# x handed over transposed, and the large weights as contiguous slabs, in a hybrid decoder layer on eight cores

### What does this kernel compute?

```python
proj = jnp.einsum('btd,de->bte', x, w_in).astype(F32)          # 2048 -> 8200 columns
rq, rk, rv, rg, mq, mk, mv, mo, mi, mf = jnp.split(proj, SPLITS, axis=-1)
ret_o, S_new = retention(rotary(rq), rotary(rk) * Dh**-0.5, rv, S_ret)   # chunks of 128 tokens
ret_o = head_norm(ret_o, ret_gn_w) * jax.nn.silu(rg)
ig = mi + bg[:4]
lf = jax.nn.log_sigmoid(mf + bg[4:])
h, C_new, n_new, m_new = mlstm(mq, mk * Dh**-0.5, mv, ig, lf, C, n, m)
m_o = head_norm(h, mlstm_gn_w) * jax.nn.sigmoid(mo)
mix = jnp.einsum('bte,ed->btd', jnp.concatenate([ret_o, m_o], axis=-1), w_out)
x1 = layer_norm(DEEPNORM_ALPHA * x + mix, ln1_g, ln1_b)
ff = jnp.square(jax.nn.relu(x1 @ w_ff1)) @ w_ff2
pe = (p @ w_pe) * jax.nn.sigmoid(x1 @ w_pe_gate)
x2 = layer_norm(DEEPNORM_ALPHA * x1 + ff + pe, ln2_g, ln2_b)
```

### What does the change do?

x comes in twice more, as `xt_own` and `xt_pre`, with features already on the first axis (made outside the device program), and is loaded by four casting DMAs per pass straight into XT, in blocks of 8 feature tiles by 512 tokens, and one more for the sample tokens. The transposes, their copies and the two buffers are gone. w_in, w_out, w_ff1, w_ff2 and w_pe_gate are handed over in the order in which the kernel reads them, so that each load is one contiguous run per partition. The gate columns are an input of their own. The residual x (`x_own`) is still loaded row-major before the output projection.

```diff
-    x_own = din("x_own", [1024, D]); x_pre = din("x_pre", [1024, D]); x_smp = din("x_smp", [16, D])
+    x_own = din("x_own", [1024, D]); x_smp = din("x_smp", [16, D])
+    xt_own = din("xt_own", [128, 16, TOK]); xt_pre = din("xt_pre", [128, 16, 1024])
...
-    w_in = din("w_in", [D, 8200]); w_out = din("w_out", [D, D]); w_ff1 = din("w_ff1", [D, 8192])
-    w_ff2 = din("w_ff2", [8192, D]); w_pe = din("w_pe", [256, D]); w_pg = din("w_pe_gate", [D, D])
+    w_in = din("w_in", [32, 128, 16 * 256]); w_gt = din("w_gt", [128, 16 * 8]); w_out = din("w_out", [4, 128, 16 * 512])
+    w_ff1 = din("w_ff1", [64, 128, 16 * 128]); w_ff2 = din("w_ff2", [8, 4, 128, 8 * 512])
+    w_pe = din("w_pe", [256, D]); w_pg = din("w_pe_gate", [8, 128, 16 * 256])
...
-    def load_w(c0, ncols=256):
+    def load_w(c0):
         s = st["wr"]; st["wr"] = (s + 1) % 4
-        P.dma("pool", WR[s][:, :, 0:ncols], w_in_v[:, :, c0:c0 + ncols], w=["WR%d" % s], sem="WR%d" % s, cost=9.0)
+        P.dma("pool", WR[s][:].rearrange("p a b -> p (a b)"), w_in[c0 // 256], w=["WR%d" % s], sem="WR%d" % s, cost=9.0)
...
-    def build_xt(src, ntiles, smp_src=None):
-        jobs = [(src[tt * 128:(tt + 1) * 128, :], 128, tt) for tt in range(ntiles)]
...
-            xin = XIN[i % 2]; xk = "XIN%d" % (i % 2)
-            P.dma("pool", xin[0:np_, :], sap, w=[xk], sem=xk, cost=5.5)
...
-                        ins = e.transpose(psb[:, q * 128:q * 128 + np_], xin[0:np_, dt * 128:(dt + 1) * 128], IDB[0:np_, 0:np_])
...
-                copy_op(ev_eng(), out, inn, r=[pk], w=["XT%d_%d" % (tt, g)])
+    def load_xt(src, with_sample):
+        for b in range(2):
+            for g in range(2):
+                dts, ts = slice(g * 8, (g + 1) * 8), slice(b * 512, (b + 1) * 512)
+                P.dma("pool", XT[:, dts, ts], src[:, dts, ts], w=["XT%d_%d" % (b, g)], sem="XT%d_%d" % (b, g), cost=9.0)
+        if with_sample:
+            P.dma("pool", XT[:, :, 1024:TOK], src[:, :, 1024:TOK], w=["XT2_0", "XT2_1"], sem="XT2")
...
-    build_xt(x_pre, 8)
-    P.dma("sp", CS[:, :, 0:1024], cs_pre_d, w=["CS", "XIN0", "XIN1"], sem="CS")
+    P.dma("sp", CS[:, :, 0:1024], cs_pre_d, w=["CS"], sem="CS")
+    load_xt(xt_pre, False)
...
-    build_xt(x_own, 8, x_smp)
-    P.dma("sp", CS[:], cs_own_d, w=["CS", "XIN0", "XIN1"], sem="CS")
+    load_xt(xt_own, True)
+    P.dma("sp", CS[:], cs_own_d, w=["CS"], sem="CS")
...
-            P.dma("pool", ring[s][:, 0:nk, :], wv[:, :, cb * 512:(cb + 1) * 512], w=["%s%d" % (rname, s)], sem="%s%d" % (rname, s), cost=16.0)
+            P.dma("pool", ring[s][:].rearrange("p a b -> p (a b)"), wv[cb], w=["%s%d" % (rname, s)], sem="%s%d" % (rname, s), cost=16.0)
...
-            P.dma("pool", W1[s][:], w1_v[:, :, ft * 128:(ft + 1) * 128], w=["W1_%d" % s], sem="W1_%d" % s, cost=5.5)
+            P.dma("pool", W1[s][:].rearrange("p a b -> p (a b)"), w_ff1[ft], w=["W1_%d" % s], sem="W1_%d" % s, cost=5.5)
...
-                P.dma("pool", WB[s][:], w2_v[:, fs * 8:(fs + 1) * 8, cb * 512:(cb + 1) * 512], w=["WB%d" % s], sem="WB%d" % s, cost=9.0)
+                P.dma("pool", WB[s][:].rearrange("p a b -> p (a b)"), w_ff2[fs, cb], w=["WB%d" % s], sem="WB%d" % s, cost=9.0)
```

More of the change, by code:

```diff
@@ L343, in build_program @@
     WR = [AR.alloc([128, 16, 256], BF16) for _ in range(4)]
-    ovl = AR.off
-    XIN = [AR.alloc([128, D], BF16) for _ in range(2)]
-    AR.off = ovl
     ROT = [AR.alloc([128, 512], F32) for _ in range(4)]
     CS = AR.alloc([128, 2, TOK], F32)
-    AR.off = max(AR.off, ovl + 2 * D * 4)
     QT = AR.alloc([128, 2, TOK], BF16)
@@ L394, in build_program @@
     TQ = AR.alloc([16, 256], F32)
-    w_in_v = w_in.rearrange("(dt p) c -> p dt c", p=128)
-    def load_w(c0, ncols=256):
+    def load_w(c0):
         s = st["wr"]; st["wr"] = (s + 1) % 4
-        P.dma("pool", WR[s][:, :, 0:ncols], w_in_v[:, :, c0:c0 + ncols], w=["WR%d" % s], sem="WR%d" % s, cost=9.0)
+        P.dma("pool", WR[s][:].rearrange("p a b -> p (a b)"), w_in[c0 // 256], w=["WR%d" % s], sem="WR%d" % s, cost=9.0)
         return WR[s], "WR%d" % s
     def xt_keys(t0, n):
-        tiles = range(t0 // 128, (t0 + n - 1) // 128 + 1)
-        return ["XT%d_%d" % (tt, g) for tt in tiles for g in range(4)]
-    def build_xt(src, ntiles, smp_src=None):
-        jobs = [(src[tt * 128:(tt + 1) * 128, :], 128, tt) for tt in range(ntiles)]
-        if smp_src is not None:
-            jobs.append((smp_src, 16, 8))
-        for i, (sap, np_, tt) in enumerate(jobs):
-            xin = XIN[i % 2]; xk = "XIN%d" % (i % 2)
-            P.dma("pool", xin[0:np_, :], sap, w=[xk], sem=xk, cost=5.5)
[L414 to L420, removed]
-                        ins = e.transpose(psb[:, q * 128:q * 128 + np_], xin[0:np_, dt * 128:(dt + 1) * 128], IDB[0:np_, 0:np_])
[L422 to L425, removed]
-                copy_op(ev_eng(), out, inn, r=[pk], w=["XT%d_%d" % (tt, g)])
+        return ["XT%d_%d" % (b, g) for b in range(t0 // 512, (t0 + n - 1) // 512 + 1) for g in range(2)]
+    def load_xt(src, with_sample):
[5 more added lines that the diff above has]
+            P.dma("pool", XT[:, :, 1024:TOK], src[:, :, 1024:TOK], w=["XT2_0", "XT2_1"], sem="XT2")
     def proj_fm(W, wk, ct, t0, n):
@@ L533, in m_chain @@
             P.op("dve", lambda e, c=c: e.tensor_tensor(MCH[:, c + 1, :], MML[:, c, :], LST[:, 0, c, :], ALU.subtract), r=["MML", "LST"], w=["MCH"])
-    P.dma("pool", WG[:], w_in_v[:, :, 8192:8200], w=["WG"], sem="WG")
-    build_xt(x_pre, 8)
-    P.dma("sp", CS[:, :, 0:1024], cs_pre_d, w=["CS", "XIN0", "XIN1"], sem="CS")
+    P.dma("pool", WG[:].rearrange("p a b -> p (a b)"), w_gt, w=["WG"], sem="WG")
+    P.dma("sp", CS[:, :, 0:1024], cs_pre_d, w=["CS"], sem="CS")
+    load_xt(xt_pre, False)
     P.op("pool", lambda e: e.memset(VEXT[:, :, 256:257], 1.0), w=["VONE"])
@@ L858, in build_program @@
     mix_keys = lambda tt: ["MIXT%d_%d" % (et, t0) for et in range(16) for t0 in ([tt * 128] if tt < 8 else [1024])]
-    w_out_v = w_out.rearrange("(et p) c -> p et c", p=128)
     def dense_tm(ACT_T, akeys_fn, wv, nk, ring, rname, evac):
@@ L878, in ev_out @@
         P.op("dve", lambda e: e.scalar_tensor_tensor(dst, dst, ALPHA, ps[0:np_, :], ALU.mult, ALU.add), r=[pk, "X1_%d" % tt], w=["X1_%d" % tt])
-    dense_tm(MIXT, mix_keys, w_out_v, 16, WO, "WO", ev_out)
+    dense_tm(MIXT, mix_keys, w_out, 16, WO, "WO", ev_out)
     def layer_norm(tt, np_, extra_r):
@@ L948, in build_program @@
         copy_op(ev_eng(), PT[:, :, tt * 128:tt * 128 + np_], pb[:, 0:256].rearrange("p (j t) -> p j t", j=2)[:, :, 0:np_], r=[pkb], w=["PT%d" % tt])
-    w_pg_v = w_pg.rearrange("(dt p) c -> p dt c", p=128)
     for cb in range(8):
         s = cb % 3
-        P.dma("pool", WB[s][:].rearrange("p a b -> p (a b)").rearrange("p (dt c) -> p dt c", dt=16), w_pg_v[:, :, cb * 256:(cb + 1) * 256], w=["WB%d" % s], sem="WB%d" % s, cost=9.0)
+        P.dma("pool", WB[s][:].rearrange("p a b -> p (a b)"), w_pg[cb], w=["WB%d" % s], sem="WB%d" % s, cost=9.0)
         Wb = WB[s][:].rearrange("p a b -> p (a b)").rearrange("p (dt c) -> p dt c", dt=16)
@@ L970, in build_program @@
     P.dma("sp", LNB[:], bcast_row(ln_d[3]), r=["WPE", "PIN"], w=["LNB"], sem="LNB")
-    w1_v = w_ff1.rearrange("(dt p) f -> p dt f", p=128)
-    w2_v = w_ff2.rearrange("(ft p) c -> p ft c", p=128)
     w1i = 0
@@ L1062, with slabs, feat @@
     A = lambda a: np.ascontiguousarray(np.asarray(a, dtype=np.float32))
+    def slabs(w, cols):
+        w = np.asarray(w)
+        k, n = w.shape
+        return A(w.reshape(k // 128, 128, n // cols, cols).transpose(2, 1, 0, 3).reshape(n // cols, 128, (k // 128) * cols))
+    def feat(x):
+        return A(np.asarray(x).T.reshape(16, 128, -1).transpose(1, 0, 2))
     shared = dict(
-        w_in=A(w_in[0]), w_out=A(w_out[0]), w_ff1=A(w_ff1[0]), w_ff2=A(w_ff2[0]), w_pe=A(w_pe[0]),
-        w_pe_gate=A(w_pe_gate[0]), ln_all=A(np.stack([ln1_g[0], ln1_b[0], ln2_g[0], ln2_b[0]])),
+        w_in=slabs(w_in[0][:, :8192], 256), w_gt=slabs(w_in[0][:, 8192:], 8)[0], w_out=slabs(w_out[0], 512),
+        w_ff1=slabs(w_ff1[0], 128), w_pe=A(w_pe[0]), w_pe_gate=slabs(w_pe_gate[0], 256),
+        w_ff2=A(np.asarray(w_ff2[0]).reshape(8, 8, 128, 4, 512).transpose(0, 3, 2, 1, 4).reshape(8, 4, 128, 4096)), ln_all=A(np.stack([ln1_g[0], ln1_b[0], ln2_g[0], ln2_b[0]])),
         b_gate=A(b_gate), gnw=A(np.concatenate([ret_gn_w[0], mlstm_gn_w[0]]).reshape(16, 128).T),
@@ L1073 @@
         m["x_own"] = A(x_prompt[s, hf * 1024:(hf + 1) * 1024])
-        m["x_pre"] = A(x_prompt[s, 0:1024])
         m["x_smp"] = A(x_sample[c * 16:(c + 1) * 16, 0])
+        m["xt_own"] = feat(np.concatenate([m["x_own"], m["x_smp"]], 0))
+        m["xt_pre"] = feat(np.asarray(x_prompt[s, 0:1024]))
         m["p_own"] = A(p_prompt[0, s, hf * 1024:(hf + 1) * 1024])
```

### Where does the old version spend its time?

How to read it: one execution, slowest core, us unless ns; L and a number is a source line. 1 busy time by engine, 2 the same in 40 slices (tenths; PEclk the granted TensorE clock), 3 DMA queues, 4 the chain that set the end, 5 groups by cost and what they waited for, 6 DMA issues and landing times.

```text
span 2863.8 us, 42398 instructions; the slowest of 8 cores (2827.2 to 2863.8 us)
## 1 busy us (share of the span) xinstructions
PE 2355.7 (82%) x14978; PEld 1323.8 (46%) x15148; DVE 1011.2 (35%) x2325; ACT 531.2 (19%) x1265; POOL 456.2 (16%) x430
## 2 busy tenths in 40 slices
PE   0799928887797887868649659999999999999993
PEld 0567716453463534435214447744444444444441
DVE  0422115444434435352611911222323233232337
ACT  0111111322324323232400411110010100101013
POOL 1121012122021000000000533311010110101007
PEclk9999958797797777868569879999999999999996
DMA  7466283655636655452394093466565755646644
GB/s 89 71 68 67 30 115 60 140 70 139 123 72 151 118 86 106 81 110 43 97 208 74 1 140 51 63 66 75 67 73 69 72 69 65 76 65 66 78 55 149
DMA packets 376721, 244.72 MB, mean 85 GB/s; under 512 B 142434, under 2 KB 370930, under 8 KB 373794
## 3 DMA queue, kind: packets, MB, share of 16 engines
q0 software_dynamic: 299408, 148.59, 43.8%
q1 hardware_dynamic: 77106, 93.40, 11.3%
HBM read 346.30 MB, written 44.24 MB: 136 GB/s over the span
## 4 chain that ended last, share of the span: by engine, by line
PE 73%; DMA 14%; DVE 5%; issue 4%; ACT 2%; POOL 1%; POOLq 0%; SPq 0%; DVEq 0%; ACTq 0%
PE ps L1002 17%; PE ps L984 16%; PE ps L469 13%; PE ps L433 12%; PE ps L871 4%; PE ps L960 4%; DMA C_s<-arena 2%; DMA arena<-x_pre 2%; DMA arena<-x_own 2%; DMA arena<-st_ret 2%; DMA retS_s<-arena 1%; DMA arena<-w_out 1%; PE psx L723 1%; DVE arena L716 1%; DMA arena<-w_pe_gate 1%
## 5 line engine op out<-in xcount | busy, mean ns | idle before, releaser
L1002 PE MATMUL ps<-arena 128*128 128x512 bf16 (+1 forms) x2256 | 500.9, 379 | 3.7 <-issue 1.3
L984 PE MATMUL ps<-arena 128*128 128x512 bf16 (+1 forms) x3015 | 466.0, 308 | 3.3 <-issue 0.2
L433 PE MATMUL ps<-arena 128*128 128x512 bf16 (+1 forms) x1995 | 368.2, 337 | 14.3 <-DVE arena L446 4.3
L469 PE MATMUL ps<-arena 128*128 128x256 bf16 (+1 forms) x3328 | 369.8, 273 | 0.0
L1002 PEld LDWEIGHTS ps<-arena 128*128 128x128 bf16 (+1 forms) x2304 | 218.1, 97 | 282.6 <-issue 24.3
L469 PEld LDWEIGHTS ps<-arena 128*128 128x128 bf16 (+1 forms) x3328 | 321.8, 97 | 42.9 <-issue 1.9
L984 PEld LDWEIGHTS ps<-arena 128*128 128x128 bf16 x3072 | 226.5, 97 | 245.4 <-issue 3.8
L1006 DVE TENSOR_TENSOR arena<-arena,ps 128x512 f32<-128x512 f32 (+1 forms) x288 | 197.1, 686 | 283.7 <-PE ps L1002 283.7
L433 PEld LDWEIGHTS ps<-arena 128*128 128x128 bf16 x2048 | 166.1, 100 | 198.6 <-issue 44.0
L73 POOL DMA_DIRECT2D arena<-w_ff x100 | 104.8, 1050 | 866.6 <-PE ps L1002 483.3
L988 ACT ACTIVATE arena<-ps 128x512 f32<-128x512 f32 (+1 forms) x192 | 88.2, 459 | 815.6 <-PE ps L984 744.5
(11 more groups left out here) (192 smaller groups left out, 1931.9 us busy)
## 6 DMA issues: line engine op xcount, KB each, us to landing
arena<-w_in POOLq DMA_DIRECT2D x48, 1024.0 KB, 12.1
arena<-w_ff POOLq DMA_DIRECT2D x36, 1024.0 KB, 9.3
arena<-w_ff POOLq DMA_DIRECT2D x64, 512.0 KB, 7.8
arena<-st_ret SPq DMA_DIRECT2D x64, 256.0 KB, 3.4
retS_s<-arena SPq DMA_DIRECT2D x64, 256.0 KB
arena<-st_C SPq DMA_DIRECT2D x64, 256.0 KB, 2.9
C_s<-arena SPq DMA_DIRECT2D x64, 256.0 KB
arena<-x_own SPq DMA_DIRECT2D x4, 2048.0 KB, 11.4
```

Source lines behind the costliest of these rows:

```text
L433: ins = e.matmul(ps[:, 0:n], W[:, dt, ct * 128:(ct + 1) * 128], XT[:, dt, t0:t0 + n], start=(dt == 0), stop=(dt == 15))
L469: ins = e.matmul(ps[0:np_, 0:ncols], XT[:, dt, tt * 128:tt * 128 + np_], W[:, dt, 0:ncols], start=(dt == 0), stop=(dt == 15))
L984: ins = e.matmul(ps[:, 0:n], W1[s][:, dt, :], X1T[:, dt, t0:t0 + n], start=(dt == 0), stop=(dt == 15))
L1002: ins = e.matmul(ps[0:np_, :], HT[:, fl, tt * 128:tt * 128 + np_], WB[s][:, fl, :], start=(fl == 0), stop=(fl == 7))
```

### How long did it take before?

| | |
|---|---|
| median of 3 runs | 2936.91 us (2871.92 to 3161.9) |
| profiled execution, slowest core: its span (no other time is recorded for it) | 2863.8 us |
| spans of the eight cores | 2827.2 to 2863.8 us |
| TensorE busy, whole span | 2355.7 us (82%) |
| TensorE busy, 15 to 107 us (x of the prefix pass) | 19.1 of 92 us |
| TensorE busy, 365 to 447 us (x of the own pass); granted clock | 20.2 of 82 us; 0.54 |
| TensorE busy, 460 to 1447 us (heads of the own pass); DMA share | 785.7 of 987 us; 0.52 |
| TensorE busy, 1842 to 2800 us (MLP); DMA share | 951.4 of 958 us; 0.60 |
| first w_out load, TensorE's wait for it | 32.4 us |
| first w_pe_gate load, TensorE's wait for it | 19.3 us |
| DMA packets | 376,721, of which 142,434 under 512 B |

### What was expected?

The prediction took TensorE's waits for x ahead of both passes' gates as the bound. It summed 72 us (x), 10 (w_out and w_pe_gate waits) and 10 (heads) to 92, from 2871.9 to 2780 us, range 2735 to 2850.

### Did it help?

Run time went down by 3.7%.

| | before | after |
|---|---|---|
| median of the runs | 2910.27 us (4 runs) | 2777.03 us (4 runs) |
| lowest run | 2871.92 us | 2773.63 us |
| span of the profiled execution, slowest core | 2863.8 us | 2776.4 us |
| last store issued, slowest core | 2860.9 us | 2767.2 us |

The ratio of after to before is 0.9628, 95% interval 0.9605 to 0.9652. Some executions of either kernel were disturbed (one die ran at a lower clock); the ratio leaves them out, the medians don't. The profiled execution of before lies low among its own kind (the slowest cores of three other executions had spans of 2875.3, 2879.6 and 2872.3 us). So the spans of the two traces differ by 87 us, where the ratio stands for about 107 us (3.72% of 2877).

What follows compares the result with a forecast made beforehand.

Steps and rivals of the forecast that it cites:

- the transposes and copies that go: Ahead of both passes' gates: transposes, about 19 us of TensorE per pass, and their copies lay inside the waits; nothing counted.
- the x term: Ahead of the gates in each pass: x goes before the weights, so gates start 36 us earlier, 72 us together.
- The 45 us: Forecast time for x's 4096 KB to land after the change, from w_out loads landing 2048 KB in 22.3 us.
- The 81 us: Time before the change from x issued to the gate matmuls' start, 25.8 to 107.1 and 365.2 to 446.7 us.
- the slab term: Contiguous slabs shorten first w_out and w_pe_gate waits by perhaps 10 us together; heads of own pass may return another 10.
- The way to the other side: Idle TensorE starts at lower clock, weights late for heads; each pass loses 30 us, ending near 2860 us; within 2% 0.07.
- The weights behind x: Weights land after x, the first due about when the gates' matmuls end, later ones while the previous is used; nothing counted.
- The MLP: Feed-forward part: TensorE busy 951 of 958 us, so nothing is to be had.

### Why was the prediction right, and where its terms were off?

**The main cause.** The kernel after takes 0.9628 of the time of before (0.9605 to 0.9652). About 65 us of it come from the two stretches in which TensorE has nothing to do until x is in: in the kernel before most x tiles queued behind four weight loads of 1 MB each, and in the kernel after x goes first. From the first load to the first gate matmul the prefix pass took 76.1 us before and 44.2 us after, the own pass 73.2 and 39.9 us. The kernel before with nothing changed but the order, the four weight loads held until the last x tile, has 41.0 and 39.8 us there and takes 0.9733 of the time. Another 34 us come from the slabs, in stretches where x plays no part, less 6.3 us that every kernel with slabs gives back between its last store and its end.

**Not the missing transposes.** The forecast counted nothing for the transposes and copies that go, since they lay inside the waits. It put the transposes at about 19 us of TensorE in each pass; that was all that TensorE did in the stretch, the gates' matmul included, and the transposes are 30.2 us in both passes together. That they cost nothing held more strictly than it was put: with slabs and the right order, but x row-major and transposed on chip, the kernel took 0.9642 of the time of before (0.9611 to 0.9672), the same as with x handed over transposed. The transposed input helped by what came with it: without two small buffers to wait for, all x loads are issued ahead of the weights. With the weights issued first, the kernel with transposed x took 0.9758, and a third of the gain was gone.

**The size of the x term.** The forecast said 36 us in each pass, from 81 us before to 45 us after. Measured were 31.9 and 33.3 us. The 45 us, two landing times of a 2 MB w_out load (22.3 us), came out at 44.2 and 39.9 us. That is in part luck: the same way of counting, landing times added up, missed by about half for four 1 MB slabs put ahead of x, which delayed it by 16.3 and 21.7 us and not by 4 x 9.1 = 36 us. The 81 us was read off the wrong mark: the line that starts at 107.1 us is a later step of the gates; the gates' first matmul, which waits for x, starts at 100.96 us. So before was 76.1 and 73.2 us, 5 and 8 us shorter than it was put.

**The size of the slab term.** The forecast had 10 us for the first w_out and w_pe_gate waits and 10 us for the heads. Measured were 7.5 + 7.2 us and 15.1 us, and 4.1 us more in the gated side input, which was not thought of: 34 us instead of 20. The too large x term and the too small slab term cancelled in part: 72 + 20 = 92 us forecast, 65 + 34 = 99 us by these stretches. Over the whole traces it is 92 us, since some 8 us are given back (6.3 us behind the last store, 1.5 us in the output projection, neither forecast), and by the ratio 107 us, mostly because the profiled execution of before lies 8.5 to 15.8 us below three others. The slabs alone gained 61 us, since they also shorten the wait of x behind the weights (by 14.0 and 9.5 us); that part isn't there to be gained when x goes first, which is why the gains of the slabs and of the order don't add up: 61 and 77 us alone, 107 us together.

In the heads the trace shows where: the state updates on VectorE (L698) wait for loads of the states, and TensorE (L693) waits for these updates. Two groups of the kernel after, with their idle time at the end of the row:

```profile
L698 DVE SCALAR_TENSOR_TENSOR arena<-arena,ps 128x512 f32<-128x512 f32 x128 | 90.7, 711 | 86.4 <-DMA arena<-st_ret 43.6
L693 PE MATMUL ps<-arena 16*128 16x256 bf16 x256 | 67.3, 379 | 59.1 <-DVE arena L698 34.6
```

In the kernel before the same two had 98.9 us of idle time, 58.1 of it for the retention states, and 71.2 us, 44.1 of it for VectorE. With x transposed but the weights row-major the stretch of the heads stayed at 976.5 us (976.7 before), with slabs but x still transposed on chip it was 965.8 us. That slabs shorten the heads is shown by this; how they do it is not. It may be that the weights spend less time on the DMA engines, which the state loads share, but the median state load landed in 3.4 us in both kernels; or that GpSimd is free sooner, as it takes 0.56 us to issue a slab of w_in and 1.17 us for a row-major load. No run told the two apart.

**What did not happen.** The way to the other side was a TensorE that starts cold and weights that come late. TensorE did stand idle through the loads, but no clock was lost by it. In the prefix pass the granted clock was 1.00 in both kernels, idle or not; in the own pass it had been as low before. Windows of the kernel after, two of the prefix pass and three of the own pass (us, busy time of TensorE, weight loads, VectorE, ScalarE, GpSimd, then granted clock, DMA share, GB/s):

```profile
25.00:50.00 25.00, 0.00 (x0) 0.00 (x0) 0.00 (x0) 0.00 (x0) 5.54 (x9) 1.00 1.03 156
50.00:70.00 20.00, 0.00 (x0) 0.00 (x0) 0.00 (x0) 0.00 (x0) 0.00 (x0) 1.00 1.06 162
...
355.00:375.00 20.00, 0.00 (x0) 0.00 (x0) 0.00 (x0) 0.00 (x0) 0.00 (x0) 0.50 1.23 154
375.00:397.00 22.00, 18.61 (x228) 16.29 (x228) 11.69 (x27) 1.37 (x7) 0.00 (x0) 0.70 0.99 166
397.00:420.00 23.00, 22.34 (x134) 10.69 (x133) 17.59 (x40) 0.46 (x2) 8.66 (x9) 1.00 0.29 55
```

0.50 of full speed is the lower level, 1.2 GHz; TensorE was at it before the own gates with no work at all, and in the kernel before with its transposes at 0.54. In both kernels it is back at the higher level, 2.4 GHz, just before the first projection: after, the clock was 0.50 to 388 us and 0.98 from there to 391 us, and the projections start at 393.6 us; before, it was 0.50 to 452 us and 1.00 from 455 us, with the projections from 458.3 us. From the first gate matmul to the first projection the own pass took 17.9 us in both kernels, so the idle TensorE took back nothing there; in the prefix pass it was 17.2 us after and 16.4 us before, at full clock in both. The weights behind x cost nothing: from the first projection of the prefix to the x of the own pass it was 247.9 us before and 248.0 us after, and with transposed x and row-major weights behind it the heads of the own pass took 976.5 us, against 976.7 us before.

**The MLP.** It was forecast to give nothing, as TensorE was busy 951 of 958 us in it. From its start to the last store it took 1018.4 us before and 1018.2 us after, although its weight loads land a third sooner (5.2 instead of 7.8 us for 512 KB of w_ff1).

**The size of the pieces and the order of the queue.** A 1 MB load of w_in, in pieces of 1 KB in HBM, landed in a median of 12.1 us before and, as one run per partition, in 9.1 us after; over all kernels it was 11.0 to 13.6 us against 9.1 to 10.1 us. The Trainium skill, Perfetto Trace Analysis, DMA Optimizations, says that DMAs under 2 KB have a notable cost for each transfer; the runs agree. An x tile issued behind four weight loads took 37 us to land, and four slabs put ahead of x delayed it by 16.3 and 21.7 us, less than four landing times of 9.1 us. The Trainium skill, DMA: Bandwidth & Descriptors, Two DMAs through the same engine are not ordered, says that within one queue of a DMA engine "descriptors *start* in order but are pipelined"; both halves fit these figures.

### What carries over to other kernels?

When an engine waits for a load, read the issuing queue in order of time and ask what was put in front of that load; here four weight loads that were needed only later stood in front of x, and holding them back, with nothing else changed, gave 2.7% of the time, where the whole change gave 3.7%. Work that moves off the chip is worth something only if it was on the path: transposes that fitted between two tile loads cost nothing here. To price a load in a full queue, don't take its landing time but what it adds to those behind it.

### What did the runs show of the hardware that was not expected?

- Four weight loads of 1024 KB ahead of most x tiles cost about 34 us when they are cut out of a row-major matrix (73.2 - 39.8 = 33.4 and 76.1 - 41.0 = 35.1 us) and about 23 us as slabs (62.1 - 38.5 = 23.6 and 63.7 - 41.2 = 22.5 us). Per load that is 8.6 and 5.8 us, where their median landing times are 12.1 and 9.1 us. Ahead of x in four large loads the slabs cost less still, 16.3 and 21.7 us.
- x as four loads in pieces of 2 KB (44.2 and 39.9 us) took no less time than x as eight tiles in rows of 8 KB through two buffers with transposes between (38.5 and 41.2 us). The two differ in one thing more: the first has the weight loads issued right behind x, the second holds them until x is in.
- x transposed came no later in front of row-major weights (42.8 and 37.8 us) than in front of slabs (44.2 and 39.9 us), 1 to 2 us earlier rather. Whether the quicker slabs take more of the DMA engines while x is still landing was not tried.
- GpSimd takes 4.6 us to issue four row-major weight loads of 1024 KB and 2.2 us for four slabs (the rows with x4 under the experiments); for all its weight loads of the MLP it is 104.8 and 53.1 us. TensorE's time in the MLP did not change by it.
- A kernel with slabs ends 9.2 us after it issues its last store, one without 2.8 to 2.9 us, on each core of the seven profiled executions.
